# Up-projection in plain float32, with the weights standing in two column tiles of 64 and the tokens passing

## The chip, the cores and the metric

The kernel runs on all 8 cores of one Trainium2 chip. Every core computes 64 of the 512 tokens (and two tokens ahead of them, the halo of the convolution, so 66 rows) with all the weights, and no core talks to another. The time of a run is that of the slowest core, in microseconds (us) on the device. The runs of the kernel before took 292.67 us (median of 3, from 292.29 to 292.68).

## The reference

One layer of a decoder trunk with D_MODEL 1024 and D_FF 2816. What matters here is its second half, behind the two token mixers:

```
x  = x + merged @ w_out
h2 = rms_norm(x, norm_ffn_g)
u  = causal_dwconv(h2 @ w_up, conv_ffn)        # w_up 1024 x 5632, width 3
gate, up = split(u, 2)
x  = x + (silu(gate) * up) @ w_down            # w_down 2816 x 1024
out = rms_norm(x, norm_final_g)
```

All inputs and weights are float32.

## The kernel before

Each core reads 63 weight tiles of 128 x 2048 float32 (1 MB each) in one fixed order from HBM, with 1 MB DMAs on SyncE's queue (line 540). They go round a ring of slots in SBUF; the load of tile n waits until TensorE is done with the tile that stood in its slot (line 539). Tiles 30 to 51 are the 22 half blocks of `w_up`, tiles 52 to 62 the 11 of `w_down`.

The work of all engines follows one list, `ORDER`: key and value projections, the mLSTM, attention with the gates beside it, the output projection ("OUT"), then 11 blocks of the up-projection, each of 256 gate and 256 up columns in two halves over the contraction ("UP", u, 0) and ("UP", u, 1), then 11 pieces of the down-projection ("DN", c) and the final norm ("SUM"). Every engine walks the list and does its own part of each item; semaphores tie them.

A product before "DN" goes through `project`: each weight tile is split into two float32r parts, `w_hi` (a copy by ScalarE, line 627) and `w_lo` (the difference, by VectorE at line 525 or GpSimd at line 610, written over the raw tile in its slot). The activations are split too. A half of UP is then 12 matmuls, in which the 66 tokens stand (128 x 66) and 512 weight columns pass: 4 of hi by hi (line 1316), 4 of hi by lo (line 1317), 4 of lo by hi (line 1321). Which tile is split when is a table (`UPPER_AT` for ScalarE, `LOWER_AT` for VectorE, `BY_POOL` for GpSimd's tiles).

The result of a block has the tokens on the partitions. ScalarE copies it to `u_sb`, scaled by the norm's factor `rstd2` (line 813), and TensorE transposes it in four pieces (item "uT", line 1531) so that the channels lie on the partitions. There the convolution runs: ScalarE multiplies by the last tap (line 822, 4 instructions of 128 x 64), VectorE adds the other two taps (line 1248, 8 instructions), ScalarE applies Silu (line 831), and VectorE multiplies gate and up into `glu` (line 1257). The PSUM bank is free after that (line 1260).

"DN" already works on raw float32 weights: `glu` (128 x 64) stands, 512 weight columns pass, and the two halves of the output columns go to PSUM partitions 0 to 63 and 64 to 127, so two column tiles of TensorE work side by side (line 1544). Each float32 matmul of the program is two load and two matmul records in the trace.

The norm's factor comes from a chain of small instructions on ScalarE and VectorE (lines 799, 1227 to 1236), while UP has begun on the unscaled values.

Of the kernel before, what the change touches and what calls it, by code (L numbers as in the profile page):

```python
# [22 lines left out]
P = 128  # L23
# [42 lines left out]
UP_BANKS = 6, 7, 0, 1  # L66
# [30 lines left out]
for _t in range(AH // 2):  # L97
# [8 lines left out]
    if _t >= 2:  # L106
# [36 lines left out]
SPLIT = LOAD_AT[("DN", 0, 0)]  # L143
# [12 lines left out]
def glu_late(item):  # L156

    if item[0] == "uT":
        return item[1]
    if item == ("DN", 2):  # L160
        return NU
    return -1
# [8 lines left out]
BY_POOL = [4, 7, 8, 10, 13, 14, 16, 18, 28, 31, 33, 44, 48, 49, 51]  # L171
# [3 lines left out]
UPPER_AT = [10, 12, 14, 15, 17, 19, 26, 37, 37, 37, 39, 39, 42, 44, 50, 52, 58, 58, 61, 62, 66, 70, 82, 85, 87,  # L175
            89, 89, 94, 97, 97, 97, 100, 100, 101, 103, 103, 105, 106, 106, 106, 107, 109, 109, 111, 111, 113,
            115, 116]
LOWER_AT = [1, 15, 19, 24, 24, 27, 28, 42, 43, 50, 51, 51, 55, 57, 67, 67, 67, 73, 75, 78, 80, 89, 91, 92, 96,
            96, 97, 101, 101, 104, 104, 104, 104, 104, 105, 106, 108, 108, 108, 108, 109, 113, 114, 116, 119,
            126, 126, 130]  # L180
# [17 lines left out]
def plan_banks():  # L198
# [19 lines left out]
    for item in ORDER:  # L218
# [10 lines left out]
        elif name == "UP":  # L229
            if item[2] == 0:  # L230
                use(item[:2], UP_BANKS[(item[1] - NU) % 4])
        elif name == "uT":
            use(item, 2 + item[1] % 4)
# [30 lines left out]
def build(nc, xT, x_tok, x_own_in, params, g_final, w_if, key_mask, valid, w, out):  # L264
    plan = plan_banks()
    ctx = ExitStack()
    with ctx:
# [12 lines left out]
        def small(name, shape, dt=F32):  # L280
            n = 4 if dt != BF16 else 2
            for s in shape[1:]:
# [34 lines left out]
        h2_hi, h2_lo = (place(n, [P, KT, NQ], F32R, at_m + SLOT + (4 + 2 * i) * TR)  # L317
                        for i, n in enumerate(("h2_hi", "h2_lo")))
# [11 lines left out]
        u_sb = [place(f"u_sb{i}", [NQ, BW], F32, a) for i, a in enumerate((at_u, at_u + BW * 4, at_r + D * 4))]  # L330
# [90 lines left out]
        def sem(name):  # L421
# [31 lines left out]
        x2_in, x2_ready, x2_sq, ss2_ready, h32_ready, h2_hi_ready, h2_lo_ready, rstd2_ready = (  # L453
            sem("x2_in"), sem("x2_ready"), sem("x2_sq"), sem("ss2_ready"), sem("h32_ready"), sem("h2_hi_ready"),
            sem("h2_lo_ready"), sem("rstd2_ready"))
# [19 lines left out]
        def B(tag):  # L475
            return ps[:, plan[tag][0], :]
# [1151 lines left out]
```

## Time and profile before

| | |
|---|---|
| runs, median | 292.67 us |
| the profiled execution: its time | 290.51 us |
| its slowest core, from the first to the last instruction | 289.0 us (core 2) |
| spans of all cores | 285.2 to 289.0 us |
| TensorE's mean granted clock, by core | 0.970 to 0.992 |
| bytes moved by the slowest core | 72.29 MB |

The profiled execution took 290.51 us and its slowest core spans 289.0 us, so 1.5 us lie around the span. It is 2.2 us shorter than the median of the runs. A busy TensorE in a trace says little of how dense its work is, since a matmul's record lasts until its results are out; the pitch from one record to the next is what counts. A stage is bound by whatever it waits for last, which the chain of waits shows.

### The profile page before, as it was taken

What the parts mean: (1) busy time and instruction counts of PE and PEld (TensorE: products, weight loads), DVE (VectorE), ACT (ScalarE), POOL (GpSimd) and SP (SyncE); (2) the same over time, 40 slices, a digit from 0 to 9 for tenths busy, and PEclk for the clock granted to TensorE, in tenths of its full rate; (3) what the DMA queues carried; (4) which work ended last, traced back from release to release, by engine and by line L of the source; (5) the groups of instructions that cost most, each with busy time, mean ns of one, the idle gap of its engine ahead of it and who ended that gap; (6) DMA issues with size and microseconds to landing.
All of it is one profiled execution on the core that took longest, in us unless ns stands there. A gap on an engine that the chain in (4) does not pass through costs nothing.

```text
span 289.0 us, 4501 instructions; the slowest of 8 cores (285.2 to 289.0 us)
## 1 busy us (share of the span) xinstructions
PE 270.1 (93%) x1327; PEld 180.3 (62%) x1327; DVE 200.3 (69%) x355; ACT 180.9 (63%) x261; POOL 86.7 (30%) x46
## 2 busy tenths in 40 slices
PE   4698989999899989999999999999999999999990
PEld 4484865787578868778655685656566665663320
DVE  0567785988867477555659899866699996675503
ACT  2547689546243586726589878438999699735401
POOL 1000008059006000784230002864400438950000
PEclk9699999999869999999999999999999999999997
DMA  6999991277820421199499999999999999999931
GB/s 89 278 310 361 308 341 35 122 277 214 296 87 0 145 86 62 29 310 312 168 315 291 336 333 337 297 378 335 330 331 330 386 330 323 339 337 344 341 126 36
DMA packets 11830, 72.29 MB, mean 250 GB/s; under 512 B 1365, under 2 KB 1621, under 8 KB 3743
## 3 DMA queue, kind: packets, MB, share of 16 engines
q1 hardware_dynamic: 11583, 71.73, 75.5%
q10 hardware_dynamic: 224, 0.28, 0.3%
q8 instruction: 11, 0.18, 0.3%
q14 instruction: 12, 0.10, 0.1%
HBM read 71.48 MB, written 0.26 MB: 248 GB/s over the span
## 4 chain that ended last, share of the span: by engine, by line
PE 60%; DVE 15%; DMA 11%; issue 6%; SPq 3%; ACT 3%; DVEq 1%; ACTq 0%
PE ps L1321 12%; PE ps L1316 12%; PE ps L1317 12%; DMA w_slot<-w 11%; PE ps L1291 5%; PE ps L1292 5%; PE ps L1293 5%; DVE w_lo L525 2%; PE ps L1328 2%; DVE cacc L1049 2%; SPq L546 2%; ACT ps L708 1%; PE ps L1502 1%; PE ps L1488 1%; PE ps L1443 1%
## 5 line engine op out<-in xcount | busy, mean ns | idle before, releaser
L610 POOL TENSOR_TENSOR w_lo<-w_slot,w_hi 128x1024 fp32r<-128x1024 f32 x30 | 83.1, 2801 | 128.8 <-ACT w_hi L627 128.8
L627 ACT ACTIVATE w_hi<-w_slot 128x2048 fp32r<-128x2048 f32 x51 | 96.3, 1917 | 26.8 <-DMA w_slot<-w 15.0
L525 DVE TENSOR_TENSOR w_lo<-w_slot,w_hi 128x2048 fp32r<-128x2048 f32 x36 | 83.1, 2331 | 4.7 <-ACT w_hi L627 2.5
L1316 PE MATMUL ps<-w_hi,h_hi 128*66 128x512 f32 x136 | 53.9, 397 | 0.1
L1317 PE MATMUL ps<-w_lo,h_hi 128*66 128x512 f32 x136 | 53.6, 394 | 0.0
L1321 PE MATMUL ps<-w_hi,h_lo 128*66 128x512 f32 x136 | 37.0, 394 | 0.0
L1291 PE MATMUL ps<-hT_hi,w_hi 128*128 128x512 f32 x64 | 26.7, 417 | 1.2 <-DVE w_lo L525 1.2
L1316 PEld LDWEIGHTS ps<-w_hi,h_hi 128*66 128x66 f32 x136 | 18.6, 136 | 12.7 <-issue 1.4
L1292 PE MATMUL ps<-hT_lo,w_hi 128*128 128x512 f32 x64 | 26.4, 412 | 0.0
L1321 PEld LDWEIGHTS ps<-w_hi,h_lo 128*66 128x66 f32 x136 | 18.4, 137 | 12.6
L1293 PE MATMUL ps<-hT_hi,w_lo 128*128 128x512 f32 x64 | 26.2, 410 | 0.0
L1248 DVE SCALAR_TENSOR_TENSOR cv<-ps,par,cv 128x64 f32<-128x64 f32 x88 | 18.9, 277 | 10.2 <-ACT cv L822 8.9
L1317 PEld LDWEIGHTS ps<-w_lo,h_hi 128*66 128x66 f32 x136 | 18.6, 137 | 11.5
L1291 PE MATMUL ps<-w_hi,hT_hi 128*128 128x512 f32 x48 | 19.4, 405 | 2.2 <-DVE w_lo L525 1.3
L1544 PE MATMUL ps<-w_slot,glu 128*64 128x512 f32 x88 | 19.8, 596 | 0.3 <-DMA w_slot<-w 0.3
L1292 PE MATMUL ps<-w_lo,hT_hi 128*128 128x512 f32 x48 | 18.8, 392 | 0.0
L1293 PE MATMUL ps<-w_hi,hT_lo 128*128 128x512 f32 x48 | 18.7, 390 | 0.0
L822 ACT ACTIVATE cv<-ps,par 128x64 f32<-128x64 f32 x44 | 10.2, 316 | 11.9 <-DVE glu L1257 11.9
L1291 PEld LDWEIGHTS ps<-hT_hi,w_hi 128*128 128x128 f32 x64 | 12.8, 200 | 4.5 <-issue 1.6
L1293 PEld LDWEIGHTS ps<-hT_hi,w_lo 128*128 128x128 f32 x64 | 12.7, 199 | 2.9
L1292 PEld LDWEIGHTS ps<-hT_lo,w_hi 128*128 128x128 f32 x64 | 12.8, 199 | 2.8
L1544 PEld LDWEIGHTS ps<-w_slot,glu 128*64 128x64 f32 x88 | 6.0, 136 | 11.5 <-issue 11.3
(258 smaller groups left out, 376.7 us busy)
## 6 DMA issues: line engine op xcount, KB each, us to landing
w_slot<-w SPq DMA_DIRECT2D x62, 1024.0 KB, 14.6
xt<-x_tok SPq DMA_DIRECT2D x4, 512.0 KB, 16.5
x_win<-xT SPq DMA_DIRECT2D x4, 256.0 KB, 7.3
w_slot<-w SPq DMA_DIRECT2D x4, 256.0 KB, 8.1
x_win<-xT SPq DMA_DIRECT2D x1, 1024.0 KB, 10.4
x_own<-x_own SPq DMA_DIRECT2D x1, 264.0 KB
x<-x_own SPq DMA_DIRECT2D x1, 264.0 KB
gF<-g_final SPq DMA_DIRECT2D x2, 128.0 KB, 11.4
```

The lines of the kernel that those rows point to most:

```text
L525: eng.tensor_tensor(lo(n), raw(n), hi(n).bitcast(F32), ALU.subtract).then_inc(done, 1)
L610: ins = pool.tensor_tensor(lo(n)[:, cols], raw(n)[:, cols], hi(n)[:, cols].bitcast(F32), ALU.subtract)
L627: act.activation(hi(n), raw(n), ACT.Copy).then_inc(hi_ready, 1)
L822: ins = act.activation(cv[:, u % 2, t, :], T(tag, 4, NQ)[:, t, HALO:], ACT.Copy, scale=par[:, c:c + 1])
L1248: ins = dve.scalar_tensor_tensor(cv[:, u % 2, t, :], T(tag, 4, NQ)[:, t, HALO - sh:NQ - sh], par[:, c:c + 1], cv[:, u % 2, t, :], ALU.mult ...
L1291: pe.matmul(dst, l_hi, r_hi, start=start, stop=False)
L1292: pe.matmul(dst, l_hi, r_lo, start=False, stop=False)
L1293: return pe.matmul(dst, l_lo, r_hi, start=False, stop=stop)
L1316: pe.matmul(dst, hi(k), wh[:, k, :], start=first and k == 0, stop=False)
L1317: pe.matmul(dst, hi(k), wl[:, k, :], start=False, stop=False)
L1321: ins = pe.matmul(dst, lo(k), wh[:, k, :], start=False, stop=last and k == KC - 1)
L1544: ins = pe.matmul(B(("DN",))[OWN * n:OWN * n + OWN, :], glu[:, 2 * c + j, :], wv[:, 2 * j + n, :], start=c == 0 and j == 0, stop=c == NU - ...
```

## The change

UP takes the raw float32 weights. The activations are not split: VectorE writes `h2` once. In a half, for each of 4 tiles of 128 output channels and each of 4 pieces of the contraction, two float32 matmuls are issued: 64 weight columns stand in column tile 0 and the next 64 in column tile 64, and the 66 tokens pass both. The result has the channels on the partitions, so `u_sb`, its copy and the transposes go. Since a token's factor now lies along the free dimension, `rstd2` is spread over the partitions by one matmul (item "rstd2"), copied once, and multiplied into each block in PSUM by VectorE. UP uses six banks in turn. The splits of the 22 UP tiles, `u_sb` and item "uT" are gone from all lists; the load order and the slots stay.

```diff
-UP_BANKS = 6, 7, 0, 1
+UP_BANKS = 2, 3, 4, 5, 0, 1
+UP_TILE = 64
...
-          ("OUT", 0, 1), ("x2T", 0), ("OUT", 1, 1), ("x2T", 1), ("UP", 0, 0), ("UP", 1, 0), ("UP", 0, 1), ("UP", 1, 1)]
+          ("OUT", 0, 1), ("x2T", 0), ("OUT", 1, 1), ("x2T", 1), ("UP", 0, 0), ("UP", 1, 0), ("UP", 0, 1), ("rstd2",), ("UP", 1, 1)]
 for _u in range(2, NU):
-    ORDER += [("UP", _u, 0), ("UP", _u, 1), ("uT", _u - 2)]
-ORDER += [("DN", 0), ("uT", NU - 2), ("DN", 1), ("uT", NU - 1)] + [("DN", _c) for _c in range(2, NU)]
+    ORDER += [("UP", _u, 0), ("UP", _u, 1)]
+ORDER += [("DN", _c) for _c in range(NU)]
...
-SPLIT = LOAD_AT[("DN", 0, 0)]
+SPLIT = LOAD_AT[("UP", 0, 0)]
...
@@ ScalarE
                 if name == "x2T":
                     u = item[1]
-                    act.wait_ge(h32_ready, u + 1)
-                    act.activation(h2_hi[:, 4 * u:4 * u + 4, :], T(tag, 4, NQ), ACT.Copy).then_inc(h2_hi_ready, 1)
...
-                    act.activation(u_sb[u % 3][:, :], B(tag)[0:NQ, :], ACT.Copy, scale=rstd2).then_inc(freesem(tag), 1)
+                    act.wait_ge(u_scaled, u + 1)
...
@@ VectorE
-                    dve.tensor_tensor(T(tag, 4, NQ), T(tag, 4, NQ),
+                    dve.tensor_tensor(h2[:, 4 * u:4 * u + 4, :], T(tag, 4, NQ),
                                       par[:, PAR_G2 + 4 * u:PAR_G2 + 4 * u + 4].unsqueeze(2).to_broadcast([P, 4, NQ]),
-                                      ALU.mult).then_inc(h32_ready, 1)
-                    dve.wait_ge(h2_hi_ready, u + 1)
-                    dve.tensor_tensor(h2_lo[:, 4 * u:4 * u + 4, :], T(tag, 4, NQ), h2_hi[:, 4 * u:4 * u + 4, :].bitcast(F32),
-                                      ALU.subtract).then_inc(h2_lo_ready, 1)
...
+                if name == "UP" and item[2]:
+                    u = item[1]
+                    if u == 0:
+                        wait_full(dve, ("rstd2",))
+                        dve.tensor_copy(rstd2F[:, :], B(("rstd2",))[:, 0:NQ]).then_inc(freesem(("rstd2",)), 1)
+                        wait_freed(dve, ("rstd2",))
+                    wait_full(dve, tag)
+                    dve.tensor_tensor(T(tag, 4, NQ), T(tag, 4, NQ), rstd2F[:, :].unsqueeze(1).to_broadcast([P, 4, NQ]),
+                                      ALU.mult).then_inc(u_scaled, 1)
...
@@ TensorE
-                    project(tag, item, NQ, lambda k: h2_hi[:, KC * half + k, :], lambda k: h2_lo[:, KC * half + k, :],
...
-                if name == "uT":
-                    wait_freed(pe, ("UP", item[1]))
-                    transposes(tag, u_sb[item[1] % 3], NQ)
+                    load = LOAD_AT[item]
+                    if half == 0:
+                        wait_bank(pe, tag)
+                    if item == ("UP", 0, 0):
+                        x2_transposes(1)
+                    pe.wait_ge(h2_ready, half + 1)
+                    pe.wait_ge(w_loaded[slot_of[load]], loads_into(load))
+                    wv = blocks(raw(load))
+                    for t in range(4):
+                        for k in range(KC):
+                            for at in range(0, P, UP_TILE):
+                                c = t * P + at
+                                ins = pe.matmul(T(tag, 4, NQ)[at:at + UP_TILE, t, :], wv[:, k, c:c + UP_TILE],
+                                                h2[:, KC * half + k, :], start=half == 0 and t == 0 and k == 0,
+                                                stop=half == 1 and t == 3 and k == KC - 1)
+                    ins.then_inc(fullsem(tag) if half else half_used, 1)
+                if name == "rstd2":
+                    wait_bank(pe, tag)
+                    pe.wait_ge(rstd2_ready, 1)
+                    pe.matmul(B(tag)[:, 0:NQ], rstd2.to_broadcast([NQ, P]), ident[0:NQ, 0:NQ], start=True,
+                              stop=True).then_inc(fullsem(tag), 1)
```

## Rows read from the trace of the kernel before

**Rows 1.** The page of the slowest core: the span, DMA in 40 slices, queues (packets, MB, share).
```profile
span 289.0 us, 4501 instructions; the slowest of 8 cores (285.2 to 289.0 us)
...
DMA  6999991277820421199499999999999999999931
...
q8 instruction: 11, 0.18, 0.3%
q14 instruction: 12, 0.10, 0.1%
```
**Rows 2.** The chain that ended last, core 2, in order of time: start, length, what.
```profile
197.10 0.24 PE ps L1316
...
257.10 0.92 PE ps L1321 x4
...
259.85 0.94 PE ps L1321 x4
...
260.85 18.72 DMA w_slot<-w
...
279.70 1.95 PE ps L1544 x8
```
**Rows 3.** Core 2 by stretches: busy time of each engine, granted clock, DMA share, GB/s.
```profile
134.00:148.00 14.00, 14.00 (x70) 9.45 (x69) 10.26 (x24) 7.65 (x11) 4.79 (x2) 1.00 0.71 241
148.00:162.00 14.00, 14.00 (x89) 8.30 (x87) 11.19 (x12) 12.50 (x18) 0.00 (x0) 1.00 1.00 301
...
246.00:260.00 14.00, 14.00 (x68) 8.52 (x67) 10.03 (x35) 7.60 (x22) 11.01 (x4) 1.00 0.99 338
260.00:274.00 14.00, 14.00 (x72) 5.13 (x72) 8.25 (x38) 6.53 (x24) 0.00 (x0) 1.00 1.00 344
```
**Rows 4.** Core 7, line 540 from 256 us on: issues of weight loads, time to landing.
```profile
core 7 of [0, 1, 2, 3, 4, 5, 6, 7], span 288.5 us
...
L540 SPq DMA_DIRECT2D w_slot<-w x2: 327/328/328, 258.1 to 260.8; - x2
...
DMA to landing us min/median/max: 16.6/16.7/16.9
```
**Rows 5.** The same of core 6.
```profile
core 6 of [0, 1, 2, 3, 4, 5, 6, 7], span 285.2 us
...
L540 SPq DMA_DIRECT2D w_slot<-w x1: 328/328/328, 257.6 to 257.6; - x1
...
DMA to landing us min/median/max: 15.8/15.8/15.8
```
**Rows 6.** Timeline of TensorE's weight loads, core 2 (128*64: rows*columns standing).
```profile
23.87 0.16 PEld L1395 LDWEIGHTS ps<-x_win,wif 128*32 128x32 f32 x8 [0.36 <-issue]
...
260.95 0.20 PEld L1544 LDWEIGHTS ps<-w_slot,glu 128*64 128x64 f32 x4
```
**Rows 7.** The chain at lines 1488 and 1458, core 2.
```profile
111.72 1.73 PE ps L1488 x16
...
161.26 0.96 PE ps L1458 x16
```
**Rows 8.** By line, core 2: durations in ns min/median/max, first and last start.
```profile
L1544 PEld LDWEIGHTS ps<-w_slot,glu x88: 132/137/137, 261.0 to 280.6; 128*64 128x64 f32 x88
...
L1214 DVE TENSOR_TENSOR ps<-ps,par x2: 434/438/442, 195.4 to 200.4; 128x264 f32<-128x264 f32 x2
...
L1236 DVE TENSOR_SCALAR nrm<-nrm x1: 209/209/209, 206.0 to 206.0; 66x1 f32<-66x1 f32 x1
```
**Rows 9.** By line and form, the costliest, core 2, whole span: count, busy, mean ns.
```profile
L1248 DVE SCALAR_TENSOR_TENSOR cv<-ps,par,cv 128x64 f32<-128x64 f32 x88 | 18.9, 277 | 10.2 <-ACT cv L822 8.9
...
L822 ACT ACTIVATE cv<-ps,par 128x64 f32<-128x64 f32 x44 | 10.2, 316 | 11.9 <-DVE glu L1257 11.9
```
**Rows 10.** Core 2 by shorter stretches, early on; columns as in rows 3.
```profile
74.00:78.00 4.00, 2.92 (x20) 2.02 (x19) 3.35 (x6) 1.69 (x3) 0.00 (x0) 0.90 0.83 270
78.00:82.00 4.00, 4.00 (x10) 3.17 (x11) 3.46 (x5) 0.20 (x2) 0.00 (x0) 0.50 0.78 254
```

More of the change, by code:

```diff
@@ L156, in glu_late @@
 def glu_late(item):
-    if item[0] == "uT":
+    if item[0] == "UP" and item[2]:
         return item[1]
@@ L166 @@
 FIRST_HALF, VALUES = LOAD_AT[(KV[-1], 0, 0)], LOAD_AT[(KV[-1], 0, 1)]
-BY_POOL = [4, 7, 8, 10, 13, 14, 16, 18, 28, 31, 33, 44, 48, 49, 51]
+BY_POOL = [4, 7, 8, 10, 13, 14, 16, 18, 28]
 BY_VECTOR = [n for n in range(SPLIT) if n not in BY_POOL]
[L175 to L180, printed above, removed]
+UPPER_AT = [10, 12, 14, 15, 17, 19, 26, 37, 37, 37, 39, 39, 42, 44, 50, 52, 58, 58, 61, 62, 66, 70, 82, 85, 87, 89]
+LOWER_AT = [1, 15, 19, 24, 24, 27, 28, 42, 43, 50, 51, 51, 55, 57, 67, 67, 67, 73, 75, 78, 80, 89, 91, 92, 96, 96]
 def tiles_at(place, at):
@@ L230, in plan_banks @@
             if item[2] == 0:
-                use(item[:2], UP_BANKS[(item[1] - NU) % 4])
-        elif name == "uT":
-            use(item, 2 + item[1] % 4)
+                use(item[:2], UP_BANKS[item[1] % len(UP_BANKS)])
+        elif name == "rstd2":
+            use(item, 7)
         elif name in ("GA", "GM", "OUT") and item[2]:
@@ L316, in build @@
         mT_hi, mT_lo = (place(n, [P, KT, NQ], F32R, at_m + SLOT + 2 * i * TR) for i, n in enumerate(("mT_hi", "mT_lo")))
-        h2_hi, h2_lo = (place(n, [P, KT, NQ], F32R, at_m + SLOT + (4 + 2 * i) * TR)
-                        for i, n in enumerate(("h2_hi", "h2_lo")))
+        h2 = place("h2", [P, KT, NQ], F32, at_m + SLOT + 4 * TR)
         x2_own = place("x2_own", [P, BW], F32, at_m)
@@ L329, in build @@
         at_p = region(4 * WIN * 4)
-        u_sb = [place(f"u_sb{i}", [NQ, BW], F32, a) for i, a in enumerate((at_u, at_u + BW * 4, at_r + D * 4))]
+        rstd2F = place("rstd2F", [P, NQ], F32, at_u)
         prob = place("prob", [NQ, 4, WIN], F32, at_p)
@@ L452, in build @@
         mrg_ready, m_hi_ready = sem("mrg_ready"), sem("m_hi_ready")
[L453 to L455 removed]
+        x2_in, x2_ready, x2_sq, ss2_ready, h2_ready, u_scaled, rstd2_ready = (
+            sem("x2_in"), sem("x2_ready"), sem("x2_sq"), sem("ss2_ready"), sem("h2_ready"),
+            sem("u_scaled"), sem("rstd2_ready"))
         glu_tap, glu_acc, glu_silu, act_ready = sem("glu_tap"), sem("glu_acc"), sem("glu_silu"), sem("act_ready")
@@ L481, in gated @@
         def gated(v):
-            return ps[:, plan[("uT", v)][0], 4 * NQ:4 * NQ + 2 * OWN].rearrange("p (a c) -> p a c", a=2)
+            return ps[:, plan[("UP", v)][0], 4 * NQ:4 * NQ + 2 * OWN].rearrange("p (a c) -> p a c", a=2)
         def fullsem(tag):
@@ L807, in consume @@
                     u = item[1]
-                    wait_full(act, tag)
-                    if u == 0:
-                        act.wait_ge(rstd2_ready, 1)
-                    if u >= 3:
-                        wait_full(act, ("uT", u - 3))
-                    act.activation(u_sb[u % 3][:, :], B(tag)[0:NQ, :], ACT.Copy, scale=rstd2).then_inc(freesem(tag), 1)
-                if name == "uT":
-                    u = item[1]
-                    wait_full(act, tag)
+                    act.wait_ge(u_scaled, u + 1)
                     if u >= 2:
@@ L1240, in consume @@
                     dve.wait_ge(glu_acc, late)
-                if name == "uT":
+                if name == "UP" and item[2]:
                     u = item[1]
@@ L1524, in _ @@
                     half = item[2]
-                    pe.wait_ge(h2_hi_ready, half + 1)
-                    project(tag, item, NQ, lambda k: h2_hi[:, KC * half + k, :], lambda k: h2_lo[:, KC * half + k, :],
-                            half == 0, half == 1, lambda: (x2_transposes(1) if item == ("UP", 0, 0) else None,
-                                                           pe.wait_ge(h2_lo_ready, half + 1)))
-                if name == "uT":
-                    wait_freed(pe, ("UP", item[1]))
-                    transposes(tag, u_sb[item[1] % 3], NQ)
+                    load = LOAD_AT[item]
[19 more added lines that the diff above has]
+                              stop=True).then_inc(fullsem(tag), 1)
                 if name == "DN":
```

6 lines of the change are left out of this document (4 added, 2 removed).

## Prediction

> **What bounds the kernel now.** I read first the page's DMA line: from the 21st of the 40 slices to the 37th it shows 9 throughout [rows 1]. By stretches, the DMA share is 0.71 at 134 to 148 us, then 1.00 from 148 to 162, and still 0.99 and 1.00 at 246 to 274, at 338 to 344 GB/s [rows 3]. So from about 148 us the DMA engines have no idle time to give back: the remaining weights arrive at one tile of 1.049 MB per 1.049 / 0.341 = 3.08 us. Then I read the chain of waits backwards from the end [rows 2]. TensorE ends UP at 260.8 (259.85 + 0.94); that frees a slot; the last weight tile is issued at 260.85 and lands 18.72 us later, at 279.57, because some 18.7 / 3.08 = 6 tiles stand in the queue before it; the last DN piece follows (279.70 + 1.95 = 281.65) and then 7.35 us of final norm and output, to 289.0. On this core TensorE and DMA run a dead heat: DN takes about 1.87 us a piece, 10 pieces from 260.95 to 279.7 leave TensorE no time to wait. The other cores tell which of the two is ahead there. Core 7 issues its last tile at 260.8 and has it after 16.6 us, at 277.4; it spans 288.5, so its DMA was done 288.5 - (277.4 + 1.95 + 7.35) = 1.8 us before TensorE needed it [rows 4]. Core 6: 257.6 + 15.8 = 273.4, floor 282.7, span 285.2, so 2.5 us [rows 5]. These cores are bound by TensorE, by 2 us; behind it stands the floor of DMA.
>
> **TensorE, before.** A half of UP takes 259.85 - 257.10 = 2.75 us [rows 2], 12 matmuls of 0.229 us. UP lasts from 197.10 to 260.8: 22 halves of 2.75 are 60.5, the rest are transposes and the x2 step.
>
> **TensorE, after.** A half is 4 x 4 x 2 = 32 matmuls of the program, 64 load and 64 matmul records. No row shows 64 columns standing with 66 passing in two column tiles, so I bound the pitch. Line 1488 (128 standing, 66 passing) needs 1.73 / 16 = 0.108 us a record; line 1458 (66 standing, 64 passing) needs 0.96 / 16 = 0.060 [rows 7]. With the same passing columns but half the standing ones the pitch nearly halves, so the load sets it, about 0.06 for 64 columns. Do loads of two column tiles run together? In DN four loads of 64 columns fit in 0.20 us [rows 6], and one lasts 0.132 to 0.137 [rows 8]: in single file, 0.06 apart, they would take 3 x 0.06 + 0.137 = 0.32; in pairs 0.06 + 0.137 = 0.20. Eight loads of 32 columns, in four column tiles, fit in 0.16 [rows 6]. So pairs run together: a half is 32 x 0.060 = 1.92 us. Lower bound, by half of line 1488: 32 x 0.054 = 1.73. Upper bound, each record alone: 64 x 0.060 = 3.84; by line 1488's full pitch it would even be 6.9. I take 1.92, the row in shape nearest.
>
> Here a rule speaks against the change. What the rows show is 8 loads within 0.16 us, with their matmuls between them [rows 6]. The Trainium skill, "TensorE: Matmul & The Clock Gate", section "Wait — 56ns, not 53.3ns?", says that without hardware decoding the sequencer spends about 62 ns per matmul, and that otherwise starts never come closer than about 25 ns. By the first a half would be 64 x 0.062 = 4.0 us, by the second it would not bind at 0.030 per record. The rows side with the second for short bursts; whether a burst of 128 instructions keeps this pace no row shows.
>
> The whole of TensorE's work behind the x2 step: UP can begin at about 198.2, since the second x2 transposes now stand before the first half (197.10, then 0.7 of VectorE and 0.25 of transposes; before they were hidden in it). 22 x 1.92 = 42.2 and 11 x 1.87 = 20.6 make 62.8, so it could end at 261.0 instead of 281.65. TensorE gets 20.6 us of slack, some 18 us beyond what it can use, as the floor of DMA stays.
>
> **The floor.** The change moves no weight byte, no load in the order and no slot. Slots come free earlier in UP, but a full queue gains nothing from that. The tile for the last half of UP lies 11 tiles before the last: 279.6 - 11 x 3.08 = 245.7. So from about half-way through UP, TensorE runs at 3.08 us a tile and waits 1.2 us in each. One thing is added to the DMA: TensorE's instructions. UP had 22 x 24 + 11 x 8 = 616 records, now 22 x 128 + 4 = 2820, so 2204 more, at (0.18 + 0.10) MB / 4501 = 62 B each [rows 1]: 0.137 MB, or 0.40 us of a full DMA.
>
> **What hides the rest.** Splits: 22 copies on ScalarE and 22 differences on VectorE and GpSimd go. They lay beside TensorE and cost nothing in the end, but a tile is now usable as it lands, which takes the risk of a late split away. The chain of a block: scale in PSUM 0.44 (as line 1214, [rows 8]), 4 x 0.316 and 8 x 0.277 [rows 9], a product about as long as a tap, 0.28, and half a dozen handovers of some 0.08 make 4.9 us on VectorE in order, against 2 x 3.08 = 6.16 for the block's tiles. While TensorE catches up (3.84 a block) VectorE falls behind, by about 1 us a block; six banks let it lag up to five blocks. It would end 11 x 4.9 = 54 us after 206, at 260, and DN c needs only block c: DN 9 is not due before 276. Hidden; it would decide from 6.2 us a block. `rstd2` is ready at 206.2 now [rows 8]; TensorE stands at the new item before the fourth half, from about 198.2 + 3 x 1.92 = 204, so it may wait up to 2.5 us with two half blocks queued behind; the slack of 18 us covers it. The x2 step loses its ScalarE copy and one VectorE difference, at most 1 us and off the path.
>
> **The sum.** For each core: landing + 0.4 + 1.95 + 7.35. Core 2: 279.6 to 289.3, where it had 289.0. Core 7: 287.1 (288.5). Core 6: 283.1 (285.2). The clock adds a little: with waits in each tile it may sometimes be at its lower level when the last DN piece comes (1.95 more for that piece); I put 0.4 for a chance in five. The slowest core then lies between 287.5 (if core 2's late last tile, 18.7 us against 15.8 to 16.6 elsewhere, was an accident) and 289.7, against 289.0; middle 288.6, that is 0.4 less. The profiled execution of 290.51 becomes 290.1. The runs were 2.2 us longer than it; I shift by that: 292.67 - 0.4 = 292.3. About 0.2% (0.6 us) is what a measurement can tell from no change, so this is no change by its size.
>
> **Rivals.**
> (A) Slower: the records of the two column tiles go in single file, by the load port or by issue. A half is 3.84, UP 84.5, DN 20.6: 198.2 + 105.1 + 7.35 = 310.7, so 21.7 more, 314.4. It decides where UP no longer fits before the floor, from (281.6 - 198.2 - 20.6) / 22 = 2.85 us a half, 0.045 a record. For it: no row shows a long burst. Against: the four loads in 0.20 us.
> (B) Slower: the clock. After a stretch in which TensorE worked on small pieces and waited, its granted clock fell from 1.00 through 0.90 to 0.50, 1.2 GHz [rows 10], and matmuls took double. In a stage that waits 1.2 of each 3.08 us this may repeat; at 0.50 UP's half would need 3.84 and a DN piece 3.74, both above 3.08, so it works without a pause and the clock can return. What is left at the end is the last piece doubled and a backlog of 0.7: up to 2.6 more, 295. Against: at 260 to 274 DN held 1.00, but without waits [rows 3].
> (C) Faster: in the runs the slowest core is bound by TensorE like cores 6 and 7, by 1.8 to 2.5, and gets this less 0.4: 1.4 to 2.1 less, 290.9. For it: two of the cores shown; against: the slowest of the profile, core 2, has no such gap, and it sets the time.
> (D) Slower: instruction fetches. Eleven packets of 16 KB for 289 us [rows 1] take 0.3% of 16 engines' time, 13.9 us, so 1.3 each; 9 more on one DMA engine would delay each tile's last part, up to 10 us, 302. Spread they are the 0.4 above.
> (E) The change doesn't do what it says, since UP is no shorter for another reason (VectorE's chain above 6.2 us a block): up to 3 us more, 295.5.
>
> **Chances.** Forecast 0.50 (its own range 291.2 to 293.5; 0.21 of it faster by over 0.2%, 0.22 within, 0.07 slower), C 0.22, B 0.12, A 0.09, D 0.04, E 0.03. Faster 0.43, within 0.2% 0.22, slower 0.35. The range takes in C and most of B and leaves out A and D: 290.0 to 295.0.
>
> **What the profile would show.** UP's matmul records in pairs a few ns apart at a pitch near 60 ns, 1.9 us a half, with TensorE waiting for `w_slot` from about the twelfth half on; DMA share 1.0 up to the last landing, that landing within 1 us of before; all cores' chains ending in a DMA; ScalarE and GpSimd near idle from 200 us; the page's instruction kinds some 0.14 MB more. Wrong would be: halves over 2.85 us, a DMA share below 1 between 148 us and the end, a last landing that is earlier by more than 1.5 us (then DMA was not the floor), or a clock of 0.5 over the last pieces.

## The result, and the profile after

The changed kernel took 303.36 us (median of 4 runs, 299.12 to 307.54), the kernel before beside it 292.48 us (median of 4, 290.7 to 292.68). In some executions of any of these kernels several cores show a lower granted clock and the time is longer (here two of the four of the changed kernel, 304.21 and 307.54 us), so the ratios in this document leave such executions out. The ratio is 1.030, with a 95% interval of 1.018 to 1.042: slower by about 3%. In a second comparison, on another chip, the same pair gave 299.85 us (4 runs) and 290.63 us (7 runs), a ratio of 1.032 (1.0255 to 1.038). The forecast was 292.3 us with a range up to 295.0; it was wrong in its sign and its size.

The profiled execution took 299.12 us. Its slowest core is core 7, which spans 297.1 us; before, core 7 spanned 288.5 us [rows 4], so 8.6 us more on the same core. The page, first some of its bars, then the queues of instructions (packets, MB, share of 16 engines), then the costliest line (count, busy time, mean ns, idle time before it and what ended it):

```profile
span 297.1 us, 6535 instructions; the slowest of 8 cores (290.7 to 297.1 us)
...
PEclk9599999999999999999999999999879796859996
DMA  6999971277804040794999999999999999999201
...
q8 instruction: 20, 0.33, 0.4%
...
q14 instruction: 10, 0.08, 0.1%
...
L1530 PE MATMUL ps<-h,w_slot 128*64 128x66 f32 x1408 | 53.9, 248 | 20.0 <-issue 20.0
```

The last line holds the answer. UP's 1408 matmul records were preceded by 20.0 us of idle time, and what ended it is "issue": TensorE waited neither for a weight tile nor for an engine. Nothing that the profile shows released it. In the PEclk line, where a 9 stands for 90% of the full clock or more, UP (the 27th slice to the 37th) is no longer 9 throughout.

The chain of waits of core 7, in order of time (start, length, what), puts that idle time in its place:

```profile
196.59 5.77 PE ps L1530 x192
202.36 0.37 PE ps L1537 x2
202.73 0.55 PE ps L1530 x13
203.28 1.81 issue
205.09 3.91 PE ps L1530 x126
209.00 3.17 issue
212.17 5.50 PE ps L1530 x117
217.67 2.31 issue
219.98 5.50 PE ps L1530 x123
...
261.92 8.70 PE ps L1530 x196
270.62 18.96 PE ps L1551 x88
```

Between stops, at a granted clock of 1.00, the work is about as dense as forecast: 126 records in 3.91 us are 0.031 us each, 1.98 us for the 64 of a half. Where the same number takes 5.5 us, the granted clock was at its lower level in part of the stretch (0.69 on average over 212.0 to 217.5 us). But after each stretch TensorE stands still, here for 1.8 to 3.2 us. UP lasts from 196.59 to 270.62, 74.0 us, 3.36 us a half; DN then runs through its 88 records in 18.96 us without a wait. Before, UP of this core ended at 260.8, where its last tile was issued [rows 4]. Before, DN of this core ended here:

```profile
265.53 15.62 PE ps L1544 x72
```

That is at 281.15 us, so what followed UP took 20.4 us, with transposes in it; now it takes 19.0. UP ends 9.8 us later and DN is 1.4 us shorter: 8.4 us of the 8.6.

The stretches of core 7 (length, busy time of PE, PEld, DVE, ACT, POOL, granted clock, DMA share, GB/s):

```profile
196.00:210.00 14.00, 11.04 (x337) 10.63 (x337) 5.80 (x25) 5.92 (x15) 0.00 (x0) 1.00 1.01 331
210.00:224.00 14.00, 9.52 (x208) 9.38 (x210) 3.32 (x14) 1.10 (x5) 0.00 (x0) 0.76 0.99 325
...
212.00:217.50 5.50, 5.33 (x125) 5.33 (x126) 1.59 (x7) 1.10 (x5) 0.00 (x0) 0.69 1.00 344
...
252.00:266.00 14.00, 10.79 (x267) 10.64 (x265) 4.71 (x20) 2.20 (x10) 0.00 (x0) 0.74 0.97 308
...
274.00:282.00 8.00, 8.00 (x40) 3.65 (x38) 0.92 (x5) 1.77 (x3) 0.00 (x0) 1.00 0.38 159
282.00:290.00 8.00, 7.57 (x36) 3.17 (x32) 0.33 (x1) 0.00 (x0) 0.00 (x0) 1.00 0.01 2
```

And line 536 of core 7 from 250 us on, the issues of weight loads (line 540 before, [rows 4]):

```profile
L536 SPq DMA_DIRECT2D w_slot<-w x7: 328/328/328, 252.4 to 270.8; - x7
...
DMA to landing us min/median/max: 6.8/7.7/9.5
```

The DMA engines are full through UP, as before [rows 3], but they are done early: the last tile is issued at 270.8 instead of 260.8 and needs some 8 us, not 16.6. It is there at about 278, as before (277.4), and the last 8 us of DN run with an idle DMA (share 0.01). Before, the DMA floor stood 1.8 us under the end of this core; now, by the same sum (278 + 1.95 + 7.35), some 9 to 10. The kernel is bound by TensorE's UP, and inside it by the stops. Core 3 shows them without the clock: in UP its granted clock left 1.00 for 3.4 us only, UP took 72.3 us, and beside a full DMA TensorE was busy for little more than half of the time:

```profile
core 3 of [0, 1, 2, 3, 4, 5, 6, 7], span 295.4 us
...
210.00:224.00 14.00, 7.82 (x251) 7.54 (x251) 5.21 (x24) 2.20 (x10) 0.00 (x0) 1.00 1.00 330
224.00:238.00 14.00, 7.81 (x251) 7.59 (x251) 4.79 (x21) 2.19 (x10) 0.00 (x0) 1.00 1.00 342
```

**Where the stops stand.** A stop is measured here from the start of the last record before it to the start of the next, so it holds 0.2 us more than the idle time. Counted in UP's matmul records, a stop over 0.6 us follows record 205, 331, 456, 582, 707, 833, 959 and so on. The places are the same on all 8 cores; 8 to 10 of the ten places have a stop on each. From one place to the next are 125 or 126 matmul records and as many weight loads; with the handful of instructions that the trace doesn't count, that is taken as 256 instructions, 16 KB at 64 bytes each. Per core the stops add up to 20.3 to 28.4 us. To each belongs one packet of 16 KB on the instruction queue q8: it ends within the stop or, for short stops, up to 0.8 us before it, and work resumes 1.4 us after its end (median of 74 stops, 1.0 to 1.6). The packet itself takes only 1.0 us (median). The DMA queues within one microsecond of the stop at 209.00 to 212.17, 209.8 to 210.8:

```profile
q8 instruction: 1, 0.02, 6.0%
```

From one such packet to the next are 6.75 us (median over 8 cores, 4.4 to 8.9), and 11 x 6.75 = 74 us is the length of UP on this core: 22 halves of 128 instructions are 11 x 256. My theory was then that TensorE works off 256 instructions in 3.9 us, while their successors take nearly 7 us to arrive beside a saturated DMA (the supply theory). The Trainium skill, "Runtime: NRT & Kernel Launch", section "Instruction fetch mechanics", says that an engine's instructions are fetched in blocks of 16 KiB, 256 at a time, the next one while the current one is executed; the places of the stops agree. It also says that the cost of crossing into the next block is mostly hidden, since instructions are dispatched more slowly than they are filled in; here the stops of 20.3 to 28.4 us a core differ from that, and the measurement decides.

### The profile page after: what moved, and what is told of

The parts are those of the page before. It is cut to its first block, busy times and chain, and to the rows that moved or that the text cites. A ratio compares the mean times of both kernels' runs of the same rounds, so it can differ in the third digit from the quotient of the medians.

```text
span 297.1 us, 6535 instructions; the slowest of 8 cores (290.7 to 297.1 us)
## 1 busy us (share of the span) xinstructions
PE 256.8 (86%) x2429; PEld 194.0 (65%) x2429; DVE 167.7 (56%) x349; ACT 134.4 (45%) x226; POOL 53.5 (18%) x34
## 4 chain that ended last, share of the span: by engine, by line
PE 57%; DVE 17%; issue 13%; DMA 5%; ACT 4%; SPq 2%; DVEq 1%; ACTq 0%
PE ps L1530 18%; PE ps L1551 6%; PE ps L1314 5%; PE ps L1309 5%; DMA w_slot<-w 5%; PE ps L1310 5%; PE ps L1284 4%; PE ps L1285 4%; PE ps L1286 4%; DVE w_lo L521 2%; DVE cacc L1036 2%; ACT ps L704 1%; PE ps L1495 1%; PE ps L1321 1%; PE ps L1481 1%
## 5 line engine op out<-in xcount | busy, mean ns | idle before, releaser
L1530 PE MATMUL ps<-h,w_slot 128*64 128x66 f32 x1408 | 53.9, 248 | 20.0 <-issue 20.0
L623 ACT ACTIVATE w_hi<-w_slot 128x2048 fp32r<-128x2048 f32 x29 | 55.1, 1918 | 27.8 <-DMA w_slot<-w 17.2
L1530 PEld LDWEIGHTS ps<-h,w_slot 128*64 128x64 f32 x1408 | 52.4, 163 | 21.3 <-issue 21.2
L606 POOL TENSOR_TENSOR w_lo<-w_slot,w_hi 128x1024 fp32r<-128x1024 f32 x18 | 49.1, 2752 | 90.4 <-ACT w_hi L623 90.4
L521 DVE TENSOR_TENSOR w_lo<-w_slot,w_hi 128x2048 fp32r<-128x2048 f32 x20 | 46.1, 2312 | 4.2 <-ACT w_hi L623 2.8
L1285 PE MATMUL ps<-hT_lo,w_hi 128*128 128x512 f32 x64 | 25.2, 393 | 0.0
L1228 DVE TENSOR_TENSOR ps<-ps,rstd2F 128x264 f32<-128x264 f32 x11 | 4.9, 442 | 31.6 <-PE ps L1530 31.4
L1309 PE MATMUL ps<-w_hi,h_hi 128*66 128x512 f32 x48 | 19.1, 399 | 0.0
L1310 PE MATMUL ps<-w_lo,h_hi 128*66 128x512 f32 x48 | 19.0, 396 | 0.0
L1551 PEld LDWEIGHTS ps<-w_slot,glu 128*64 128x64 f32 x88 | 8.6, 137 | 9.7 <-issue 9.7
L1314 PE MATMUL ps<-w_hi,h_lo 128*66 128x512 f32 x48 | 13.1, 395 | 0.0
```

Of the source, the lines that this page charges most:

```text
L521: eng.tensor_tensor(lo(n), raw(n), hi(n).bitcast(F32), ALU.subtract).then_inc(done, 1)
L606: ins = pool.tensor_tensor(lo(n)[:, cols], raw(n)[:, cols], hi(n)[:, cols].bitcast(F32), ALU.subtract)
L623: act.activation(hi(n), raw(n), ACT.Copy).then_inc(hi_ready, 1)
L1285: pe.matmul(dst, l_hi, r_lo, start=False, stop=False)
L1309: pe.matmul(dst, hi(k), wh[:, k, :], start=first and k == 0, stop=False)
L1310: pe.matmul(dst, hi(k), wl[:, k, :], start=False, stop=False)
```

## The experiments

The kernels of one group ran on the same chip, beside the kernel before. In the first group (the four experiments up to the two widths) the kernel before took 301.17 us (median of 7 runs, 299.3 to 301.95), and in all seven its cores 0 to 3 had a mean granted clock of only 0.91 to 0.94, against 0.95 to 0.99 on the others. So no distance to the kernel before can be taken from that group; I use its traces, and the order of its kernels only with care.

### One column tile left out

```diff
-                            for at in range(0, P, UP_TILE):
+                            for at in (0,):
```

> The changed kernel, but UP issues only the matmuls of column tile 0, so half of the up-projection is left out. Loads, waits and order stay. TensorE's own time for a half should stay (32 records at about 0.06 us = 1.9 us, since the second tile ran beside the first), while the instructions are halved. Theory S (supply: TensorE stops each 256 instructions for the next 16 KB of them, which takes some 6.5 us from one to the next; in the changed kernel 256 instructions are worked off in 3.9 us): 256 instructions now last 4 x 1.9 = 7.7 us, so the stops of 2 to 3.8 us vanish, a half keeps to DMA's 3.1 us, UP ends at about 248 us and the slowest core at 287 to 290. Theory C (the granted clock falls because TensorE waits in each tile, and that alone costs the 8 us): TensorE waits as much or more, the clock falls as often, and the slowest core stays above 293. Theory A (the two tiles go in single file): the half falls from 3.4 to 1.9 us as well, but the stops, being none of its doing, stay at one in 126 matmul records.

Measured: 291.17 us (2 runs, 290.55 and 291.79), spans 282.0 to 289.9 us. Its slowest core, core 5, in the chain of waits:

```profile
198.90 5.77 PE ps L1530 x96
204.67 0.37 PE ps L1537 x2
205.03 15.16 PE ps L1530 x256
...
220.25 27.59 DMA w_slot<-w
...
250.11 30.10 DMA w_slot<-w
...
280.34 1.95 PE ps L1551 x8
```

```profile
205.00:220.00 15.00, 15.00 (x257) 15.00 (x257) 9.11 (x40) 4.34 (x19) 0.00 (x0) 1.00 1.00 335
```

This is the cleanest of the experiments, because it leaves TensorE's own time as it was. 96 records take 5.77 us, just what 192 took in the changed kernel: 0.060 us each for one column tile, 0.030 for two side by side. So the load of 64 columns sets the pace, and pairs do run together. A half takes 1.9 us in both kernels, but here it is 64 instructions and not 128, and 256 records go by in 15.16 us without a stop, at a granted clock of 1.00 and a DMA share of 1.00 (second view). The waits that there are (0.6 to 2 us before a half, from the 480th record on at the earliest) end with a weight tile, as the forecast had them, and the end is the DMA's: the last tile issued from 250.11 lands 30.10 us later, DN's last piece follows. At the same length of work and half the instructions, the stops are gone. Half of the matmuls are gone too, which this experiment can't tell from the instructions.

### The same work in half the instructions

```diff
-UP_TILE = 64
+UP_TILE = 128
```

> The changed kernel with one tile of 128 columns in place of two of 64: 64 instructions a half in place of 128, the whole computation. By the pitch of line 1488 before (0.108 us a record) a half is 32 x 0.108 = 3.5 us of dense work. Theory S: 256 instructions last 13.8 us, no stops; UP is 22 x 3.5 = 77 us, from 196 to 273, then 20.6 and 7.4: 301 on each core, with little spread between cores and the clock at 1.00 in UP. Theory C: the clock stays up too, as there are no waits: same time; so this run tells S and C apart only by whether stops at a fixed count of instructions remain. Theory A: a half is 3.84, 309.

Measured: 377.48 us (374.58 and 380.38), but seven of the eight cores of the profiled execution span 300.5 to 307.6 us. On those UP took 78.7 us, 3.58 us a half, 0.112 us a record, near line 1488's pitch of 0.108 [rows 7], and it had no stop. Core 5 took 372.7 us. Two of the stretches of it and of core 2, 210 to 224 us (columns as above):

```profile
core 2 of [0, 1, 2, 3, 4, 5, 6, 7], span 303.7 us
...
210.00:224.00 14.00, 14.00 (x128) 14.00 (x127) 6.34 (x28) 2.48 (x11) 0.00 (x0) 1.00 0.90 315
```

```profile
core 5 of [0, 1, 2, 3, 4, 5, 6, 7], span 372.7 us
...
210.00:224.00 14.00, 14.00 (x67) 14.00 (x67) 3.03 (x13) 2.14 (x9) 0.00 (x0) 0.50 0.52 151
```

One core held a granted clock of 0.50, the level of 1.2 GHz, through nearly the whole of UP (148.9 us long) and did 67 records where the others did 128, busy throughout. In the other run it was three cores (1, 2 and 3, spans of 372.6 to 378.5 us). Why these cores and not others stays open. So UP at 128 columns is bound by its own weight loads and matmuls, not by supply. For the question of the stops: half the instructions in nearly twice the time, no stops. Beside this kernel, two column tiles of 64 do the same product in 1.98 us of dense work instead of 3.58; that gain of the change is real.

### A quarter of the load

```diff
-                sp.dma_start(raw(n), w[n]).then_inc(w_loaded[slot_of[n]], 16)
+                part = slice(0, BW) if n >= SPLIT else slice(0, CHUNK)
+                sp.dma_start(raw(n)[:, part], w[n][:, part]).then_inc(w_loaded[slot_of[n]], 16)
...
```

UP and DN use the 512 columns that are loaded four times over, so this leaves out three quarters of the weights; TensorE's instructions are those of the changed kernel.

> The changed kernel, but from tile 30 on only a quarter of each weight tile is loaded (in rows of 2 KB) and used four times over, so the products of UP and DN are not those of the layer. TensorE has the same instructions; the DMA engines are three quarters idle from about 180 us. It asks whether a fetch of instructions is slow because it stands behind weights. S with a queue: the stops of 2 to 3.8 us shrink to under 1 us or vanish, UP is 22 x 1.95 = 43 to 50 us, the slowest core ends near 196 + 47 + 20.6 + 7.4 = 271 us. S with a latency of its own: the stops stay at 2 to 3 us, UP is about 70 us, the core ends at 294. C: TensorE no longer waits for weights, the clock stays at 1.00 apart from what the stops do.

Measured: 278.02 us (3 runs, 277.08 to 281.09); UP takes 46.5 to 48.8 us. On cores 0 to 3 of the profiled execution the granted clock was lower in parts of UP (0.84 to 0.93 on average), so the lines are from core 4, where it was 1.00 throughout. The chain of waits, and in a second view the stretches:

```profile
211.25 3.91 PE ps L1531 x116
215.16 0.64 issue
215.79 3.90 PE ps L1531 x125
219.70 1.51 issue
221.21 3.91 PE ps L1531 x126
225.11 0.14 issue
```

```profile
205.00:219.00 14.00, 11.64 (x389) 11.41 (x386) 7.95 (x34) 3.96 (x18) 0.00 (x0) 1.00 0.66 138
219.00:233.00 14.00, 11.76 (x380) 11.27 (x377) 7.07 (x30) 3.00 (x15) 0.00 (x0) 1.00 0.45 118
```

TensorE's own work is as dense as in the changed kernel, 3.91 us for 126 records. With the DMA at 0.37 to 0.66 of its time, the stops over 0.6 us on cores 4 to 7 fall to 3 to 5 a core and 3.1 to 5.4 us in sum, from 8 to 10 and over 20, still after the same records (456, 582, 707, ...). On cores 0 to 3 they are 1 to 3, up to 2.2 us, where the lower clock also leaves the fetches more time. The packets are 4.4 us apart (median of cores 4 to 7) instead of 6.75, which they could not be if a fetch took 6.75 us by itself. So most of the stop is the fetch's wait beside other transfers. Even here TensorE (3.9 us) is a little quicker than its supply.

### Fewer instructions in part of the tiles

Two of the four output tiles of a half stand in two column tiles of 64, two in one of 128: 96 instructions a half.

```diff
-                            for at in range(0, P, UP_TILE):
+                            wide = UP_TILE if t < 2 else P
+                            for at in range(0, P, wide):
...
```

> The changed kernel with the first two of the four channel tiles of a half in two column tiles of 64 and the last two in one tile of 128: the whole computation with 96 instructions a half in place of 128. Dense, a half is 0.96 + 16 x 0.108 = 2.7 us, and 256 instructions last 7.2 us, just above the 6.5 us that a fetch seems to take. Theory S: the stops shrink to under 1 us each, UP takes 60 to 64 us (64 with DMA), and the slowest core ends at 287 to 291, so the time is about that of the kernel before or 1 us less. Theory C: TensorE waits 0.4 us a tile, the clock should fall less often; 290 to 294. Theory A: a half is 1.92 + 1.73 = 3.65, the end at 304. If the change between the two widths drains TensorE, some 0.2 us per half come on top.

Measured: 297.7 us (5 runs, 296.59 to 299.24). No core has a stop, and UP takes 66.4 us on each of the eight: with the stops their scatter is gone too (68.7 to 74.4 us in the changed kernel). TensorE's own work for a half is longer here, 3.02 us, and still UP is shorter. It was 0.3 us a half more than expected, and the time was well above the 287 to 291 us expected of the slowest core; a later experiment explains part of it.

### The size of the descriptors

The remaining question was what the fetch waits for, and whether it could be helped without touching TensorE: by the number of descriptors ahead of it, or by bytes. In these kernels the weights of UP and DN are stored so that a row of a tile is not read in one piece of 8 KB but in pieces of 2 KB or 4 KB. First the changed kernel again:

> The changed kernel once more, beside the kernel before on the same chip, since the two have so far run on different ones. Theory S (stops for instructions) and theory C (clock) both expect about 8 to 11 us over the kernel before; that it is equal or faster here would say that the chip, not the change, made the difference.

Measured: 299.85 us (298.22 to 301.02), ratio 1.032; UP 68.6 to 71.1 us, 9 or 10 stops a core, 19.9 to 25.2 us in sum. The finding repeats on another chip.

```diff
+PIECES = 4
-                sp.dma_start(raw(n), w[n]).then_inc(w_loaded[slot_of[n]], 16)
+                if n >= SPLIT:
+                    sp.dma_start(raw(n).rearrange("p (h c) -> p h c", h=PIECES), w[n].rearrange("p (h c) -> (p h) c", h=PIECES).rearrange("(h p) c -> p h c", h=PIECES)).then_inc(w_loaded[slot_of[n]], 16)
+                else:
+                    sp.dma_start(raw(n), w[n]).then_inc(w_loaded[slot_of[n]], 16)
...
```

> The changed kernel with the weights of UP and DN stored so that each DMA descriptor is 2 KB instead of 8 KB; the same bytes, the same instructions, the DMA just as full. Theory S with the fetch standing behind a number of descriptors in its engine's queue: the wait shrinks with their size, from about 6.5 us between fetches to some 4, the stops from 2 to 3.8 us to under 1 us, the slowest core gets 6 to 9 us shorter than the changed kernel, unless the smaller descriptors cost bandwidth (2 KB rows took 84 ns at the start of the kernel, 24 GB/s per engine where 8 KB rows take 309 ns, 26.5 GB/s). Theory S with the fetch standing behind bytes or behind bandwidth: the stops stay at 2 to 3.8 us and the time stays. Theory C: the same time as the changed kernel.

Measured: 302.01 us, ratio 1.0405 (1.033 to 1.048); 9 or 10 stops, 22.5 to 27.0 us. With `PIECES = 2`:

> The same with descriptors of 4 KB. Queue of descriptors: the stops about half as long as in the changed kernel, 1 to 2 us, and 3 to 6 us off the time. Bytes or bandwidth: no change.

Measured: 299.98 us, ratio 1.031 (1.024 to 1.038); 9 to 11 stops, 20.2 to 25.2 us. The same pieces of 4 KB together with the two widths:

> Two widths of tiles (the first two channel tiles in column tiles of 64, the last two in one of 128), and descriptors of 4 KB. Two widths alone left no stop over 0.35 us in UP and a half at 3.0 us. Theory S: nothing is left for the smaller descriptors to mend, so the time is that of two widths alone, 1 to 4 us under the kernel before; if the smaller descriptors cost bandwidth, that shows here as a later last landing.

Measured: 294.57 us, ratio 1.014 (1.008 to 1.0205); no stops, UP again 66.4 us on every core. The forecast of 1 to 4 us under the kernel before missed: it is 1.4% over it. Smaller descriptors do not help: within the scatter from core to core, the stops are what they were. The fetch does not gain from a finer grain of the transfers beside it; what helps is less traffic or fewer instructions a microsecond.

### How many instructions fit: 96, 104, 112

The second half of a block goes through its output tiles backwards, so the width changes once a half:

```diff
-                    for t in range(4):
+                    for t in (range(4) if half == 0 else range(3, -1, -1)):
+                        wide = UP_TILE if t < 2 else P
...
```

> Two output tiles of a half stand in two column tiles of 64 and two in one of 128, 96 instructions a half as in e7_two_widths_4k (3.02 us a half, 66.4 us of UP on every core), but the second half of each block goes through its tiles backwards, so that the width changes once a half and not twice. Supply theory with a price for a change of width: (3.02 - 2.69) / 2 = 0.165 us a change, so 2.86 us a half, UP 63 us, no stops (256 instructions per 7.6 us), about 3.5 us under e7's distance to the kernel before, so within 1 us of the kernel before. Rival: the extra 0.33 us has nothing to do with the change of width (wide tiles simply cost more): UP stays at 66.4 us and the time 1.4% over before.

Measured: 292.94 us (10 runs) beside 292.6 us before (13 runs), ratio 1.001 (0.998 to 1.004): no change. UP takes 63.7 to 64.7 us, 2.90 us a half instead of 3.02. Core 2, its slowest, in the chain of waits and by stretches:

```profile
210.04 54.71 PE ps L1531 x912
...
264.75 18.91 PE ps L1552 x88
```

```profile
205.00:219.00 14.00, 14.00 (x228) 13.65 (x229) 4.88 (x21) 2.67 (x11) 0.00 (x0) 1.00 0.99 337
219.00:233.00 14.00, 14.00 (x232) 13.65 (x226) 5.95 (x26) 3.29 (x15) 0.00 (x0) 1.00 1.02 353
```

912 records without a stop, at a clock of 1.00 and beside a full DMA: on this core TensorE is never idle to the end of UP. The packets of q8 say why. From the first matmul behind a place where 256 instructions end (counted as above), it takes 5.1 us here until the packet for the next place has ended (median of 8 cores, by the trace), about as long as in the changed kernel (5.5 us). But here 256 instructions take 7.7 us, so the packet ends 2.8 us before it is needed, more than the 1.4 us after which work resumed at the stops. One change of width fewer saved (66.4 - 63.7) / 22 = 0.12 us a half; I had expected 0.165. The price belongs to the change of width, then, for the most part. With `wide = UP_TILE if t < 3 - item[1] % 2 else P`, three tiles narrow in even blocks and two in odd ones:

> As e8_one_switch, but three tiles narrow and one wide in even blocks, two and two in odd ones: 104 instructions a half on average. Supply theory: TensorE's own time is (2.48 + 2.86) / 2 = 2.67 us a half, supply 104 x 6.5 / 256 = 2.64 us, both meet: short stops under 0.6 us, UP 59 to 60 us, and the end 2 us or so behind the floor of the DMA: 1 to 2 us faster than the kernel before. Rival (stops come wherever narrow tiles stand in a row, not by count): stops of 2 us in the even blocks, UP above 64 us, slower than before.

Measured: 296.41 us, ratio 1.014 (1.007 to 1.021). The expected gain of 1 to 2 us missed. In its profiled execution the granted clock stayed at 1.00 through UP on cores 0, 5 and 6 alone, where UP takes 63.9 to 65.3 us; on the others it averaged 0.90 to 0.95 and UP took 67.2 to 71.2 us. There are 3 to 5 stops a core, 4.3 to 5.9 us in sum. They stand after matmul records 329, 455, 705, 830, 954 and 1080: spaced by one or two times 256 instructions again, not by block. Both kinds of block have them. With `wide = UP_TILE if t < 3 else P`, 112 instructions:

> Three tiles narrow, one wide in every block, one change of width a half: 112 instructions a half. TensorE's own time 3 x 0.48 + 0.87 + 0.165 = 2.48 us a half, supply 112 x 6.5 / 256 = 2.84. Supply theory: UP 62 to 63 us, with a stop of 0.7 us or so in every 256 instructions, so no faster than e8_one_switch although TensorE's own work is 0.38 us a half shorter. Rival (no supply bound here): UP 55 us, no stops, faster than e9_two_three.

Measured: 297.49 us, ratio 1.019 (1.011 to 1.027). From the page:

```profile
L1531 PE MATMUL ps<-h,w_slot 128*64 128x66 f32 (+1 forms) x1232 | 58.2, 235 | 10.7 <-issue 10.7
```

6 to 8 stops a core, 9.0 to 12.4 us in sum; UP 65.2 to 70.2 us. Although TensorE's own work is shorter than in the kernel with 96 instructions (58.2 us busy on this core, against 63.9), UP is longer. The supply theory gave the direction; both lengths it had too short, 59 to 60 and 62 to 63. It reckoned with 6.5 us for every fetch. The packets' distance is 7.1 us in the middle here and scatters between 6.1 and 9.1, and a fetch that is early gives nothing back for one that is late; that this scatter makes the rest of the difference is argued, not shown.

Set side by side, at a full DMA:

| instructions a half | TensorE's own time for 256 instructions | stops a core, their sum | UP |
|---|---|---|---|
| 64 (one column tile left out) | 7.6 us | none of this kind | 45.5 to 51.0 us, DMA-bound at its end |
| 96, one change of width | 7.7 us | 0 or 1, up to 1.0 us | 63.7 to 64.7 us |
| 104 | about 6.7 us | 3 to 5, 4.3 to 5.9 us | 63.9 to 65.3 us at a clock of 1.00, up to 71.2 us on the rest |
| 112 | about 5.8 us | 6 to 8, 9.0 to 12.4 us | 65.2 to 70.2 us |
| 128 (the change) | 3.9 us | 8 to 10, 20.3 to 28.4 us | 68.7 to 74.4 us |

The own time is a half's dense length by 256 over its instructions: 1.9 and 2.90 us for the first two; for 104 and 112 the 63.9 and 65.2 us of the least held up core less its stops (4.4 and 9.0 us), divided by 22; 1.98 us for the last.

### Half the matmuls, the same number of instructions

The last rival was that not the number of instructions makes the stops but the matmuls or their loads in two column tiles. Half of UP is left out again, and four empty instructions stand behind each matmul that is left:

```diff
-                            for at in range(0, P, UP_TILE):
+                            for at in (0,):
...
+                                for _ in range(4):
+                                    pe.nop()
```

> Half of UP is left out (the second column tile), as in e1_one_tile, which had no stops, but behind each of the 16 matmuls left in a half stand four empty instructions, so a half has 128 instructions again, as the changed kernel. If the stops come from the number of instructions, they come back: 8 to 10 stops, every 256 instructions, about 3.1 us a half, UP near 68 us, the time near that of the changed kernel (3% over before), although the matmuls are half. If they come from the matmuls or their loads (density of work in two column tiles, the port), there are none, and the time stays at the floor, 1 to 3% under before.

Measured: 348.76 us, ratio 1.19; neither theory gave that. The page of its slowest core, core 0, and one stretch of it:

```profile
PEclk9699999996999999999999965555555555555997
...
q8 instruction: 20, 0.33, 0.4%
```

```profile
205.00:219.00 14.00, 13.60 (x83) 11.85 (x83) 0.78 (x4) 1.91 (x4) 0.00 (x0) 0.50 0.92 310
```

The empty instructions are fetched like others: 20 packets and 0.33 MB, as in the changed kernel, where without them there were 14 packets (0.23 MB). But they are not free: a half takes 5.4 us, nearly all of UP is at a granted clock of 0.50, and 256 instructions last 10.8 us, longer than a fetch needs. How much of the 5.4 us is the clock and how much the empty instructions, this run does not tell. There are no supply stops, as there need not be at that pace. This experiment did not put the question it was made for. What speaks against this rival are the places instead: in all kernels with stops these stand 256 instructions apart, or a multiple of it, and each with its packet of the instruction queue, whatever mixture of widths lies between; and a lighter DMA, which touches no matmul, takes most of their time away.

## Why the prediction was wrong

**What bound the kernel before: right.** Cores bound by TensorE with the DMA's floor a little behind. The experiment with one column tile ran into that floor: its last tile landed at 280.2 us, where the cores shown before had it at 273.4 to 279.6.

**A half of UP, 1.92 us: right as TensorE's own time, wrong as the time of a half.** Of the bounds given (1.73, 3.84, 6.9), pairs side by side was the one, 1.98 us measured in the dense stretches. The step that failed is the sentence behind it: 22 x 1.92 = 42.2 us of UP. A burst was measured before over 8 loads [rows 6], and the text itself said that no row shows whether 128 instructions keep this pace. They do, but behind every 256 the next are not there in time. A half took 3.1 to 3.4 us, over the 2.85 us from which the text held that the forecast falls. The issue rule weighed there would have made it 4.0 us in every stretch; the dense stretches show 31 ns a matmul record (126 in 3.91 us). By the Trainium skill, "TensorE: Matmul & The Clock Gate", section "Wait — 56ns, not 53.3ns?", about 62 ns pass per matmul without hardware decoding; the pace measured here is not held to that figure, and no run shows which way of decoding was in use.

**"TensorE's instructions: 0.137 MB, or 0.40 us": the bytes right, the quantity wrong.** The two instruction queues moved 0.33 + 0.08 = 0.41 MB, 0.13 more than before [rows 1]. As a load on the DMA that is as small as reckoned. What was not asked is when these bytes are needed: every 256 instructions the engine can go no further without them, and beside a full DMA they come some 6.75 us after the last ones. Before, 256 instructions of UP were some nine halves of 2.75 us [rows 2], 25 us, and no fetch was late there. The figures for it stood in the text: 24 instructions a half (28 with the transposes) before and 128 after, and eleven packets of 16 KB in 289 us.

**Rival D named the cause and mispriced it.** It took the fetches as the disturber (a tile's last part late by 1.3 us each); they are the disturbed. Its 302 us lies near the result, but out of nine tiles delayed by a packet's length, and nothing of that kind was seen: the last tile landed at about 278 us, as before. That its figure lies close is luck. The real price is 8 to 10 stops a core, of 2.0 to 2.8 us on average. It had a chance of 0.04, and the range left it out.

**Rival A, single file: wrong** in its mechanism; pairs run together. Its threshold, 2.85 us a half, was the right one to name, and more than one mechanism could have crossed it.

**Rival B, the clock: seen, but elsewhere.** The granted clock fell to 0.50 in parts of UP (0.76 and 0.74 in two stretches of core 7), at the ends of stops and not at the end of the kernel; DN ran at 1.00. In the kernels with 96 instructions, which have almost no stops, it was 1.00 through UP on every core, so here the falls came with the stops; that the stops cause them is argued. Stops are not the only way to it: with 128 columns one core, and with the empty instructions all, were at 0.50 without any. What it costs by itself is bounded by core 7: 74.0 us of UP, less 21.8 of stops and 22 x 1.98 = 43.6 of dense work, leaves 8.6 us, in which the step for `rstd2` (0.37) and shorter stops are too; on core 0, whose clock was higher (mean 0.950 against 0.939), it leaves 68.7 - 20.3 - 43.6 = 4.8 us, and on core 3, with 3.4 us at 0.50 in UP, 72.3 - 28.4 - 43.6 = 0.3 us. Since a slower TensorE also gives the next fetch more time, these are not losses to be added.

**The slack of 20.6 us, and with it the floor.** It did not come. UP and DN took 74.0 + 19.0 = 93.0 us on core 7, where 83.4 were there (281.6 - 198.2). The floor itself was sound: with UP out of the way the DMA ends the kernel.

**What hides the rest: right as far as seen.** Line 1228, VectorE's new multiply, waited 31.4 us for TensorE in all, and TensorE nowhere for it, though UP was slower than forecast. Nor did it on core 4 with a quarter of the load, where UP took 48.8 us. The item for `rstd2` is passed in 0.37 us.

**The chances.** Slower had 0.35, of which 0.12 were the clock, 0.09 single file and 0.07 the forecast's own scatter; nearest to what came was a case with 0.04, and that with another mechanism. No rival asked how long TensorE may go on working at a rate that no stage of the kernel before had.

## What to carry to other kernels

A change that multiplies the instructions of an engine has to be priced in instructions per microsecond, beside what the DMA does at that moment, and not in bytes. In this kernel 256 instructions of TensorE in 7.7 us were supplied beside a full DMA, in 5.8 us no longer, and at 3.9 us each stop took 2.0 to 2.8 us on average; idle time before the costliest line that "issue" ends, at the same count of instructions on every core, is its sign in a profile. Where a cut into column tiles is worth its load time, cut only as many tiles as the supply bears: here two of four, with one change of width a half, brought the time back to that of the kernel before, but no version that computes the whole layer was shown to be faster than it. Blocks that alternate between narrow tiles and the old split products were not tried.

## What the runs showed of the hardware that was not expected

- The fetch of 256 instructions of TensorE: the packets are 6.75 us apart beside a DMA share of 1.00, 4.4 us at shares of 0.37 to 0.66, where TensorE itself needs 3.9; the packet itself takes 1.0 us, and work resumes 1.4 us after it ends. Descriptors of 2, 4 or 8 KB in the weight loads beside it made no difference.
- A change between column tiles of 64 and one of 128 costs about 0.12 us, an estimate (one fewer in each half, 66.4 to 63.7 us over 22 halves).
- Two column tiles of 64 with 66 passing halve the pitch: 0.060 us a record for one, 0.030 for two (5.77 us for 96 and for 192 records).
- A stream of float32 matmuls with 128 columns standing can run at a granted clock of 0.50 for 148.9 us on one core while seven others hold the higher level and need 78.7 us.
- Empty instructions on TensorE are fetched like others and are not cheap: 64 of them among the 64 records of a half took it from 1.9 us at a granted clock of 1.00 to 5.4 us at 0.50.
